# Attention scores: the relative bias added by VectorE out of the bank, in place of TensorE's identity products

## The edit

The identity products go, and the score products start their bank themselves. VectorE adds the bias to the scores, reading the bank, and writes the logits to one of three buffers in SBUF, which now lie in another tile (M, columns 8192 to 9727). One maximum over 512 columns a head pair replaces the two out of the banks. ScalarE takes the exponential in place, in SBUF. TensorE's scores(u+2) wait for the maxima of unit u and no longer for its exponentials, and the wait for the load of the bias goes from TensorE to VectorE, ahead of the loop.

```diff
--- before.py
+++ after.py
@@ -1165,7 +1165,8 @@
     QP = spare[:, 6144:7168].rearrange("p (c t) -> p c t", c=4)
     KP = spare[:, 7168:7680].rearrange("p (g t) -> p g t", g=2)
     VP = spare[:, 7680:7936].rearrange("p (t n) -> p t n", t=NT)
-    LG = [sc[:, 512 * u:512 * u + 512].rearrange("p (s m) -> p s m", s=2) for u in range(2)]
+    LG = [k.M[:, 8192 + 512 * u:8704 + 512 * u].rearrange("p (s m) -> p s m", s=2) for u in range(3)]
+    by_head = BIAS.rearrange("p (h m) -> p h m", m=SPAN)
     PT = [sc[:, 1024 + 512 * u:1536 + 512 * u].rearrange("p (s c q) -> p s c q", s=2, c=NT) for u in range(2)]
     own_sink = k.small[:, 346:354]
     stat = [[k.small[:, 360 + 8 * u + 2 * i:362 + 8 * u + 2 * i] for i in range(4)] for u in range(2)]
@@ -1181,8 +1182,6 @@
 
         @block.tensor
         def _(pe):
-            pe.wait_ge(bias_loaded.h, bias_loaded.at(16 * KVH))
-
             def scores(i, u):
 
                 n = UNITS * i + u
@@ -1190,14 +1189,10 @@
                 if u == 0:
                     pe.wait_ge(head_ready.h, head_ready.at(i + 1))
                 if u >= 2:
-                    pe.wait_ge(probs_raw.h, probs_raw.at(n - 1))
-                for s in range(2):
-                    at = (GR * g + 2 * pr + s) * SPAN + P - t * P
-                    nc.tensor.matmul(k.bank[2 * (u % 2) + s][:, 0:SEQ], k.ident, BIAS[:, bass.ds(i * 2 * GR * SPAN + at, SEQ)],
-                                     start=True, stop=False)
+                    pe.wait_ge(maxed.h, maxed.at(n - 1))
                 for s in range(2):
                     last = nc.tensor.matmul(k.bank[2 * (u % 2) + s][:, 0:SEQ], QP[64 * s:64 * s + 64, 2 * g + pr, t * P:(t + 1) * P],
-                                            KP[64 * s:64 * s + 64, g, :], start=False, stop=True)
+                                            KP[64 * s:64 * s + 64, g, :], start=True, stop=True)
                 last.then_inc(scores_done.h, 1)
 
             def turn(i, u):
@@ -1206,7 +1201,7 @@
                 for s in range(2):
                     for c in range(NT):
                         last = nc.tensor.transpose(k.bank[4 + u % 2][:, (2 * s + c) * P:(2 * s + c + 1) * P],
-                                                   LG[u % 2][:, s, c * P:(c + 1) * P], k.ident)
+                                                   LG[u % 3][:, s, c * P:(c + 1) * P], k.ident)
                 last.then_inc(turned.h, 1)
 
             def values(i, u):
@@ -1236,7 +1231,7 @@
                 nmx, rs, es, _ = stat[u % 2]
                 act.wait_ge(maxed.h, maxed.at(UNITS * i + u + 1))
                 for s in range(2):
-                    nc.scalar.activation(LG[u % 2][:, s, :], k.bank[2 * (u % 2) + s][:, 0:SEQ], ACT.Exp, bias=nmx[:, s:s + 1],
+                    nc.scalar.activation(LG[u % 3][:, s, :], LG[u % 3][:, s, :], ACT.Exp, bias=nmx[:, s:s + 1],
                                          accum_out=rs[:, s:s + 1])
                 nc.scalar.activation(es, es, ACT.Exp).then_inc(probs_raw.h, 1)
 
@@ -1256,6 +1251,7 @@
 
         @block.vector
         def _(dve):
+            dve.wait_ge(bias_loaded.h, bias_loaded.at(16 * KVH))
             with dve.Fori(0, KVH // 2) as i:
                 nc.vector.tensor_copy(QP, QT[:, bass.ds(4 * i, 4), :])
                 nc.vector.tensor_copy(KP, KT[:, bass.ds(2 * i, 2), :])
@@ -1278,8 +1274,14 @@
                     nmx, rs, es, den = stat[u % 2]
                     sink = own_sink[:, GR * g + 2 * pr:GR * g + 2 * pr + 2]
                     dve.wait_ge(scores_done.h, scores_done.at(UNITS * i + u + 1))
-                    signal(nc.vector.tensor_reduce(nmx[:, 0:1], k.bank[2 * (u % 2)][:, 0:SEQ], AX.X, ALU.max, negate=True))
-                    link(nc.vector.tensor_reduce(nmx[:, 1:2], k.bank[2 * (u % 2) + 1][:, 0:SEQ], AX.X, ALU.max, negate=True))
+                    if u >= 3:
+                        dve.wait_ge(turned.h, turned.at(UNITS * i + u - 2))
+                    for s in range(2):
+                        head = by_head[:, bass.ds(2 * GR * i + GR * g + 2 * pr + s, 1), P - t * P:P - t * P + SEQ]
+                        last = nc.vector.tensor_tensor(LG[u % 3][:, s, :], k.bank[2 * (u % 2) + s][:, 0:SEQ],
+                                                       head.rearrange("p o m -> p (o m)"), ALU.add)
+                    link(last)
+                    link(nc.vector.tensor_reduce(nmx[:, 0:2], LG[u % 3], AX.X, ALU.max, negate=True))
                     link(nc.vector.tensor_tensor(nmx, nmx, sink, ALU.min))
                     nc.vector.tensor_tensor(es, nmx, sink, ALU.subtract).then_inc(maxed.h, 1)
 
@@ -1289,7 +1291,7 @@
                     link(nc.vector.tensor_tensor(den, rs, es, ALU.add))
                     link(nc.vector.reciprocal(den, den))
                     for s in range(2):
-                        last = nc.vector.tensor_scalar(LG[u % 2][:, s, :], LG[u % 2][:, s, :], den[:, s:s + 1], None, ALU.mult)
+                        last = nc.vector.tensor_scalar(LG[u % 3][:, s, :], LG[u % 3][:, s, :], den[:, s:s + 1], None, ALU.mult)
                     last.then_inc(probs_ready.h, 1)
 
                 def keep(u):
```

## The computation

```python
logits = jnp.einsum("bqgrd,bkgd->bgrqk", qj, kj, preferred_element_type=F32) + bias
kpos = start - ATT_WINDOW + jnp.arange(ATT_KSPAN)
valid = in_window & ((kpos >= 0) & (kpos < s))[None, :]
logits = jnp.where(valid, logits, -jnp.inf)
mx = jnp.maximum(jnp.max(logits, -1), sink_l)
p = jnp.exp(logits - mx[..., None])
den = jnp.sum(p, -1) + jnp.exp(sink_l - mx)
o = jnp.einsum("bgrqk,bkgd->bqgrd", p / den[..., None], vj.astype(F32))
```

## The kernel as it stood

| what | value |
|---|---|
| median of 3 runs | 1878.39 us (1870.38 to 1878.83) |
| profiled execution, its time | 1880.06 us |
| profiled execution, its span | 1878.1 us |
| mean granted TensorE clock | 0.957 |
| PE busy | 1667.1 us (89%) |
| DVE busy | 617.1 us (33%) |
| ACT busy | 355.5 us (19%) |
| attention loop, 618 to 674 us: PE, DVE, ACT busy | 47.31, 35.95, 26.34 us |

### Profiler output for the unedited kernel

How to read it: one execution, slowest core, us unless ns; L and a number is a source line. 1 busy time by engine, 2 the same in 40 slices (tenths; PEclk the granted TensorE clock), 3 DMA queues, 4 the chain that set the end, 5 groups by cost and what they waited for, 6 DMA issues and landing times. The chain is left out here.

```text
span 1878.1 us, 20199 instructions
## 1 busy us (share of the span) xinstructions
PE 1667.1 (89%) x7907; PEld 926.6 (49%) x7907; DVE 617.1 (33%) x1736; ACT 355.5 (19%) x875; POOL 111.2 (6%) x81
## 2 busy tenths in 40 slices
PE   6898589999989898999979999998899769899996
PEld 5787474333337544333337533333688656433332
DVE  0676733111121523111123311112378663311113
ACT  1353121101012422110010210001253312210101
POOL 1021100000000000000000000000011300000000
PEclk8998899999999999999999999999899879999998
DMA  8601159999996338999988699998740225899995
GB/s 214 194 9 35 39 182 353 365 392 398 393 397 220 119 112 300 394 397 393 392 319 312 222 365 393 397 393 283 196 122 12 65 79 203 318 393 396 394 393 196
DMA packets 262651, 504.61 MB, mean 269 GB/s; under 512 B 29689, under 2 KB 82537, under 8 KB 262554
## 3 DMA queue, kind: packets, MB, share of 16 engines
q1 hardware_dynamic: 257338, 484.39, 71.1%
q0 software_dynamic: 5216, 18.88, 2.5%
HBM read 495.86 MB, written 7.38 MB: 268 GB/s over the span
## 5 line engine op out<-in xcount | busy, mean ns | idle before, releaser
L613 PE MATMUL bank<-WGU,SC 128*64 128x512 f32 x1536 | 339.2, 594 | 2.7 <-ACT SC L665 2.7
L613 PEld LDWEIGHTS bank<-WGU,SC 128*64 128x64 f32 x1536 | 107.6, 137 | 210.9 <-issue 207.5
L647 PE MATMUL bank<-WD,SC 128*64 128x512 f32 x640 | 148.7, 597 | 17.3 <-ACT SC L674 12.4
L721 DVE COPY XT<-bank 64x512 f32<-64x512 f32 x128 | 88.1, 688 | 227.7 <-PE bank L647 226.9
L613 PE MATMUL bank<-M,SC 128*64 128x512 f32 x512 | 120.7, 624 | 9.6 <-DMA M<-moe_w_up 9.6
L658 PE MATMUL bank<-XT,SC 128*128 128x512 f32 x256 | 117.9, 604 | 5.9 <-DVE XT L721 5.9
L715 DVE TENSOR_TENSOR SC<-SC,bank 128x256 f32<-128x256 f32 x64 | 26.7, 416 | 280.0 <-ACT SC L670 280.0
L670 ACT ACTIVATE SC<-bank 128x256 f32<-128x256 f32 x64 | 24.5, 383 | 473.5 <-PE bank L613 473.5
L1531 PE MATMUL bank<-XT,WGU 128*128 128x256 f32 x384 | 91.0, 396 | 12.1 <-ACT WGU L1928 12.1
L1531 PE MATMUL bank<-XT,M 128*128 128x256 f32 x384 | 87.2, 386 | 13.5 <-PEq L153 9.9
L647 PE MATMUL bank<-M,SC 128*64 128x512 f32 x384 | 89.7, 598 | 9.3 <-ACT SC L674 9.3
(11 more groups left out here) (246 smaller groups left out, 2067.3 us busy)
## 6 DMA issues: line engine op xcount, KB each, us to landing
WGU<-moe_w_gate SPq DMA_DIRECT2D x96, 1024.0 KB, 14.4
WGU<-moe_w_up SPq DMA_DIRECT2D x96, 1024.0 KB, 14.3
WD<-moe_w_down SPq DMA_DIRECT2D x40, 2048.0 KB, 17.1
M<-moe_w_down SPq DMA_DIRECT2D x24, 2048.0 KB, 19.0
M<-moe_w_gate SPq DMA_DIRECT2D x32, 1024.0 KB, 16.0
M<-moe_w_up SPq DMA_DIRECT2D x32, 1024.0 KB, 15.5
M<-a_w_in SPq DMA_DIRECT2D x24, 512.0 KB, 6.4
WGU<-a_w_in SPq DMA_DIRECT2D x24, 512.0 KB, 6.7
```

What stands on the lines that cost most here:

```text
L613: last = k.nc.tensor.matmul(k.bank[6][64 * c:64 * c + 64, :], self.T["XG"][:, kk, 64 * b:64 * b + 64], weights[:, kk, :, 256 * c:256 * c + ...
L647: last = k.nc.tensor.matmul(k.bank[7][64 * c:64 * c + 64, :], self.T["HT"][:, f % 2, f // 2, :], weights[:, f, 512 * c:512 * c + 512], sta ...
L721: last = self.k.nc.vector.tensor_copy(self.T["Y"][64 * b:64 * b + 64, 512 * c:512 * c + 512], self.k.bank[7][64 * c:64 * c + 64, :])
```

## Measured

Change in run time: +0.33%.

The changed kernel takes 1882.52 us (median of 9 runs, 1881.16 to 1885.15), the kernel before 1878.39 us (median of 9 runs in the same comparison, 1870.38 to 1879.83). The ratio is 1.0033, with a 95% interval of 1.002 to 1.0046: slower, by a third of a per cent. The profiled execution took 1884.42 us, its span is 1882.6 us.

The account below looks back on a forecast made before the run. The prediction took TensorE to set the attention loop's pace before and VectorE after; +2.5 us from slower units and -2.5 us from two starts sum to about zero, giving 1878 us, range 1870 to 1884 us.

Parts of the forecast that it names:

- the expected sum of about zero: Layer 1 attention loop: +2.5 us from about 12 slower units against -2.5 us from two starts; within 0.5% had chance 0.84.
- TensorE set the pace before: Layer 1 attention loop before the change: TensorE works without a wait, 2.87 us a unit; VectorE works about 2.36 us.
- removing the identity products is a gain by itself: Attention loop: two identity products fewer take 1.06 us from TensorE's unit, leaving about 1.81 us.
- VectorE's added maximum over 512 columns: Attention loop units: one more maximum, about 0.72 us with hand-over, makes VectorE's unit 3.08 us, so VectorE sets the pace.
- the added 0.21 us a unit: Attention loop: VectorE's 3.08 us unit against 2.87 before; about 12 of 16 units at this pace give +2.5 us.
- each start of the loop gains about 1.25 us: Two loop starts: 1.84 us of bias products go, longer maxima give about 0.6 back; -2.5 us for two.
- the case of a loop at the lower clock: Attention loop: TensorE's 1.81 us stretches to some 3.6, about 0.7 us more a unit, near 1889 us; slower by over 0.5%: 0.09.
- TensorE's own 1.81 us: Attention loop: TensorE's forecast work in one unit once the two identity products are gone.

## Afterwards

### Why the prediction was nearly right in size and wrong in direction

The forecast was no change, 1878 us, and the kernel is 0.33% slower (1882.52 us, ratio 1.002 to 1.0046). The time lies inside the stated range of 1870 to 1884 us and inside the half per cent that was given the most weight, but the kernel is clearly slower, and the expected sum of about zero isn't what happened. The loop of the attention layer is counted here from VectorE's first copy of the queries to its last copy of an output; its ramp is the first two units of each of its two iterations, its drain the last two. The main cause of the loss is TensorE's clock. It stayed at 1.2 GHz for nearly the whole first iteration of the loop and much of the second, where before it was at 2.4 GHz after a few microseconds. With nothing changed but idle products in TensorE's long waits, at the head of each iteration, in the ramp and in the drain, the clock was 1.00 of full speed throughout, the loop took 61.65 us instead of 67.45 and 69.93 in two traces of the change, and the kernel took 1878.4 us, beside 1883.55 for the change and 1878.67 for the kernel before on the same chip. At the full clock, then, the sum of about zero held: that loop was 0.95 us longer than the one before.

- **That TensorE set the pace before, and that removing the identity products is a gain by itself: right.** With the products alone taken away from the kernel before, the loop fell from 60.70 to 54.13 us, and the kernel took 1872.39 us beside 1878.8.
- **That VectorE's added maximum over 512 columns takes that gain back: right, and somewhat too dear.** The instruction takes 0.69 us, as forecast. The unit was forecast at 3.08 us and measured at 2.97 us at the full clock, so the added 0.21 us a unit over 2.87 were really 0.10. Most of the difference is overlap: before, VectorE idled between the divide and the first maximum, and the forecast took only that idle time off; with no wait there, the next instruction, now the add, starts 0.53 us after the divide, whose own length is 0.62 us. The Trainium skill, VectorE: DVE Perf Modes, section "The TRN2 errata", gives (N+151)/0.96 ns for an fp32 tensor_tensor add, 691 ns for 512 columns; the 128x512 add in the trace of the kernel before agrees, with 691 ns, and the maximum over 512 columns took 0.69 us too.
- **That each start of the loop gains about 1.25 us, as the identity products in front of the first scores go: right.** From the first copy to the first divide VectorE took 7.99 us before and 6.60 us after in the first iteration, 7.98 and 6.78 us in the second: gains of 1.39 and 1.20 us.
- **That the clock stays as it was, on which the sum of zero rested: this step failed.** The forecast priced the identity products at each start at the low clock and all units at the full one, 3.08 us each. Measured was 3.64 us a unit at the low clock, 0.77 more than before, through the first iteration and part of the second. The forecast did name the case of a loop at the lower clock, with 0.7 us more a unit in all 16 units and about 1889 us, gave slower by over 0.5% a chance of 9%, and had no term for a loop that is at the low clock in part. Its 0.7 us is close to the 0.77 measured, but by luck, as the next point shows, and its total of 1889 us was too high by some 6 us. That the time still lies inside the range is luck as well: the loop lost 6.75 and 9.23 us in the two traces, and part of it came back outside the loop.
- **How the low clock costs time: not as the forecast's case of a slower loop had it.** That case saw TensorE's own 1.81 us stretch until they fill 3.6 us. The trace shows TensorE idle for 0.3 us and VectorE for 0.6 us of each such unit, so neither is full: the serial way transposes, values, copy, divide takes 3.64 us when its TensorE parts are slow. At the full clock the same way is short enough (2.69 us a unit in the drain of the kernel before, where nothing else sets the pace) to hide behind VectorE's unit.
- **Why the clock was lost: by the two halves of the change together.** Taking the products away alone left the clock to recover at about 625 us. VectorE's add and long maximum with the products still made beside them had the full clock from 624 to 644 us (that kernel took 1887.6 us, for its units of 3.12 us and a drain at the low clock). With both, TensorE has little to do in the ramp and waits twice for VectorE, 1.23 and 1.63 us, and the clock wasn't back before 667 us. When the head of the loop alone was filled, the first scores ran at the full clock and it was lost at 625.44 us, behind waits of 1.66 and 2.15 us; that kernel took 1889.78 us. The runs show that filling head, ramp and drain together holds the clock; they don't show what it is in the steady units of the changed kernel that lets it stay low for so long, nor what brought it back in the second iteration.
- **The loss in the loop is larger than in the kernel.** In the first trace of the change the loop was 6.75 us longer and the residual products behind it 2.70 us, at the low clock; in the second the loop was 9.23 us longer and those products took no more than before. The medians of the kernel rose by 4.1 and 4.9 us. In the first trace some 6.3 us came back at the end of layer 2's experts (a wait of 5.52 us where the trace of before had 8.87, and fillers behind it of 5.50 and 8.43 us). Such ends come out at one of two values in kernels with and without the change; why, and whether the change has a hand in the short one of layer 2 that both its traces have, isn't settled. It makes runs of one kernel differ by some microseconds.

The Trainium skill, TensorE: Matmul & The Clock Gate, Part 1, says that "the default state is throttled, and activity releases the throttle", with two levels of 1.2 and 2.4 GHz. The traces agree on the two levels (0.50 and 1.00, with 1.23 and 0.70 us for the same pair of products). That activity releases the throttle fits the kernel before, where TensorE worked on from 617.60 us and had a pair of 0.70 us at 621.93; it doesn't fit the changed kernel, where TensorE was busy for 3.71 of the 4.00 us from 632 to 636 us and the granted clock stayed at 0.50 until 667 us.

### What to carry to other kernels

When work goes from TensorE to another engine, price the loop twice, at 2.4 and at 1.2 GHz, and look at the ramp: if the first units make TensorE wait for the other engine, the whole loop can run at the low clock, although its steady state at the full clock would hold it. Price the low clock along the serial way through all engines, not by TensorE's busy time. If the transfer is to be kept, idle products in the waits of head, ramp and drain brought back the 5 us here (1878.4 beside 1883.55 us), which is level with the kernel before and no gain over it; filling only the head brought nothing back (1889.78 us).

### What the runs showed of the hardware that wasn't expected

TensorE stayed at 1.2 GHz from 619 to 667 us in the changed kernel though it idled only 0.3 us of each 3.64 us unit, and it stayed at 2.4 GHz in the filled one though it idled 1.05 us of each 2.95 us unit. The same steady work was thus found at either clock. What lay before it mattered, as only the waits outside the steady units had been filled. It isn't the whole account: in the second iteration the clock came back amid unchanged units, at 667 us in one execution and between 675 and 676 us in the other.

The clock also fell in the drain of the changed kernel, between 680 and 681 us. It didn't in the drains of the second iteration of the kernel before and of the kernel without the products, whose TensorE has the same work there and the same waits of about 1.45 us. With VectorE's longer unit it fell there in each trace in which the drain wasn't filled, also with the products put back. Why is not shown.
